# Early products behind the last head of a layer instead of between its last two heads

## The chip, the cores and the metric

The kernel runs on one core of one Trainium2 chip. The metric is the time on the device in microseconds, as the median of several executions. A core has TensorE (matrix products into PSUM), VectorE, ScalarE, GpSimd (here mostly the issuer of gathers by index) and SyncE (the issuer of plain transfers). They run at the same time and wait for each other through semaphores. Transfers run on 16 DMA engines.

## The reference

Two blocks are computed in sequence on 512 tokens of width 1024, in float32. Each mixes the tokens and then applies a feed-forward part that looks up experts by product keys, for tiles of 128 tokens:

```
q = (xb @ w_q).reshape(T, 8, 2, 128)                 # 8 heads, two halves
s = einsum('thpd,hpkd->thpk', q, sub_keys)           # 128 keys a half
sv, si = top_k(s, 16)                                # then the top 16 of 256 sums
gate = softmax(top_s)
u = expert_u[eidx];  act = gelu(einsum('thkd,td->thk', u, xb))
v = expert_v[eidx];  out = einsum('thk,thkd->td', gate * act, v)
```

Behind the first block's lookup come its last normalisation and the second block's own, and with their result the second block's mixing, whose first step is a product with `w_in_2` (columns for `b_gate`, `c_gate`, `v_conv`, `u_pool`). Behind the second block's lookup comes

```
gate = sigmoid(rms_norm(h, g_ple) @ w_ple_gate)
h = h + gate * (p @ w_ple_proj)
out = rms_norm(h, g_final)
```

## The kernel before

The lookup part is `peer(layer, ...)`, once for layer 0 (first block) and once for layer 1 (second block), written out for each engine. It goes over 4 tiles of 128 tokens with 8 heads each, so 32 heads (index `j`, `h = j % 8`) in a layer. For each head 16 experts per token are needed. GpSimd gathers for each rank one row of 1024 numbers for each of the 128 tokens from the first table (U, into `scr`, L644) and one from the second (V, into `ring`, L653). VectorE takes the dot products with U (L1894); ScalarE takes GELU (L1381) and spreads the weights (L1390); TensorE multiplies the V rows by the spread weights and sums them in PSUM (L1044, in `add_up(j)`).

`add_up` works in four blocks `b` of four ranks. Eight buffers `v_rows` hold V rows, so the ranks of block b use the buffers of block b - 2: the gather of a rank waits on the semaphore `v_used` for the row eight ranks earlier, and TensorE waits on `v_loaded`. The trace counts each float32 product as two instructions; a block is `x16` there and `x8` in the lists of order.

Each engine's program is one fixed order; nothing is scheduled at run time. `beside` is a dictionary from a head of the last tile (0 to 7) to work that an engine does behind this head. TensorE's `beside` in layer 0 holds the transposing products of tiles 0 to 2 for the norm "gm" (`tile_rows`, behind heads 2 to 4) and `early_products`: the first two pairs of output columns of the mixing, (`cc`, 0), (`cv`, 0), (`cc`, 1), (`cv`, 1), for the 384 tokens of the first three tiles (instructions `128x384`). The last tile's 128 tokens follow behind `peer` (`late`, `128x128`), after VectorE has added the last head's sum to X (L1909, L1911), the norms' squares (ScalarE L1211), roots (L1216) and the diagonal (VectorE L1546), and after `tile_rows("gm", 3)`.

In layer 1 it holds `tile_rows("gp", t)` and the gates of tiles 0 and 1 (`gates(0)` behind head 4, `gates(1)` in `second_gates`), 16 products of `128x512` each. Behind `peer` follow `p_cols()` (transposes of p, L1145, into the two PSUM banks 6 and 7 that the gates use too), `gates(2)`, `products(t)`, the last tile's rows, `gates(3)` and `products(3)`.

ScalarE's fixed order at the end of layer 1 is not part of the diff. Its sigmoids of `gates(1)` stand behind its part of `peer`, ahead of the last tile's square:

```
            gates(1)
            act.wait_ge(x_added, 1 + 2 * TT)
            tile_square("gp", TT - 1)
            tile_root("gp", TT - 1)
            for k in range(2):
                copy_out(pT[:, k, :], "pT", k).then_inc(emptied["A"], 1)
            gates(2)
```

Of the kernel before, what the change touches and what calls it, by code (L numbers as in the profile page):

```python
# [35 lines left out]
PH = 8  # L36
# [57 lines left out]
def chunk_number(name, col=0):  # L94
    return CHUNKS.index((name, col))
# [202 lines left out]
def build(nc, a, consts, inv_counts, out):  # L298
    jobs = plan_jobs()
    with ExitStack() as ctx:  # L300
# [29 lines left out]
        def at(base, off, *dims):  # L330
            n = int(np.prod(dims))
            v = base[:, off:off + n]
            if len(dims) == 1:
                return v
            if len(dims) == 2:
                return v.rearrange("p (a b) -> p a b", b=dims[1])
            return v.rearrange("p (a b c) -> p a b c", b=dims[1], c=dims[2])
# [153 lines left out]
        def empty(eng, *name):  # L491

            n = jobs.number(*name)
            eng.wait_ge(emptied[jobs.who[n]], jobs.rank[n])
# [181 lines left out]
        def _(pe):  # L676
# [20 lines left out]
            def tile_rows(name, t):  # L697

                i = DIAGS.index((name, t))
                pe.wait_ge(t_diag, i + 1)  # L700
                for half in range(2):
                    o = begin("nt", name, t, half)
                    for k in range(4):
                        c0 = (4 * half + k) * P
                        last = mm(o[:, k * P:(k + 1) * P], X[:, t, c0:c0 + P], tile_diag[:, i % 3, :], 0, 1)
                    last.then_inc(bank_ready, 1)
# [381 lines left out]
            def mix_products(o, c0, tokens):  # L1088
                for k in range(KT):
                    last = mm(o[:, tokens], w_in_2[:, k, c0:c0 + P], hT[:, k, tokens], k, KT)  # L1090
                return last
# [7 lines left out]
            begun = [("cc", 0, 0), ("cv", 0, CW), ("cc", 1, P), ("cv", 1, CW + P)]  # L1099

            def early_products(which):
                pe.wait_ge(w_q_in, 32)

                pe.wait_ge(s_copied, TT * PH)
                pe.wait_ge(idx_packed, TT * PH)
                pe.wait_ge(w_packed, TT * PH)
                empty(pe, "nt", "gm", TT - 2, 0)
                empty(pe, "nt", "gm", TT - 2, 1)
                for name, j, c0 in which:
                    mix_products(psum[jobs.bank[jobs.number(name, j)]], c0, early)  # L1110

            beside = {2 + t: (lambda t=t: tile_rows("gm", t)) for t in range(TT - 1)}
            beside[PH - 2] = lambda: early_products(begun[:2])
            beside[PH - 1] = lambda: early_products(begun[2:])
            peer(0, raw_keys.rearrange("p h s d -> p (h s) d"), "wo", w, "n1", beside)
            tile_rows("gm", TT - 1)
            all_empty(pe, "nt", "gm", TT - 1, 1)
# [56 lines left out]
                gates(1)  # L1174

            beside = {1 + t: (lambda t=t: tile_rows("gp", t)) for t in range(TT - 1)}
            beside.update({4: first_gates, 6: second_gates})
            peer(1, at(ring, (chunk_number("keys_2") % RING) * KT * CW, 2 * PH, P), "wo2", w, "gf", beside)
            p_cols()
            gates(2)  # L1180
# [897 lines left out]
```

## Time and profile before

| | |
|---|---|
| median of 3 runs | 3512.23 us (3511.88 to 3513.95) |
| profiled execution, its own time | 3511.46 us |
| its span in the trace | 3509.5 us |
| TensorE busy | 1965.3 us (56%) |
| VectorE busy | 2016.0 us (57%) |
| GpSimd busy | 2066.5 us (59%) |
| mean granted clock of TensorE | 0.725 of full |
| layer 0, last head's last block to the tile's rows | 1908.25 to 1921.92 us |
| layer 1, last head's last block to the end | 3443.64 to 3509.5 us |

Times in the trace are microseconds from the start of the span. "Busy" counts an engine's own instructions, not its waits; a gather on GpSimd is the 0.94 us in which it is issued, not the transfer. A row of the timeline merges instructions of one kind: its start, its length, the engine, the line of the program, what it writes and reads, how many, and in brackets the idle time before it and what ended that. The clock is TensorE's, as a share of its full 2.4 GHz; its two levels are 0.50 and 1.00.

### The profile page before, as it was taken

What the parts mean: (1) busy time and instruction counts of PE and PEld (TensorE: products, weight loads), DVE (VectorE), ACT (ScalarE), POOL (GpSimd) and SP (SyncE); (2) the same over time, 40 slices, a digit from 0 to 9 for tenths busy, and PEclk for the clock granted to TensorE, in tenths of its full rate; (3) what the DMA queues carried; (4) which work ended last, traced back from release to release, by engine and by line L of the source; (5) the groups of instructions that cost most, each with busy time, mean ns of one, the idle gap of its engine ahead of it and who ended that gap; (6) DMA issues with size and microseconds to landing.
All of it is one profiled execution on the core that took longest, in us unless ns stands there. A gap on an engine that the chain in (4) does not pass through costs nothing.

```text
span 3509.5 us, 30318 instructions
## 1 busy us (share of the span) xinstructions
PE 1965.3 (56%) x9949; PEld 939.4 (27%) x9949; DVE 2016.0 (57%) x4967; ACT 685.9 (20%) x1897; POOL 2066.5 (59%) x2098
## 2 busy tenths in 40 slices
PE   8998996444444444443446984444444444434457
PEld 3554653111221121121212452121211111112212
DVE  1244427666666666665762247666666666666632
ACT  3021223121112111122221022111111112121212
POOL 1313215777677767776773027777677677767660
PEclk9999798676666666666657996766666766666668
DMA  6212147999999999999998259999999999999992
GB/s 230 76 68 108 48 156 268 409 409 409 387 409 409 409 385 409 409 409 402 409 409 303 72 194 391 409 409 409 389 409 409 395 408 409 409 407 409 408 368 76
DMA packets 334191, 1168.08 MB, mean 333 GB/s; under 512 B 36026, under 2 KB 39380, under 8 KB 331732
## 3 DMA queue, kind: packets, MB, share of 16 engines
q0 software_dynamic: 294912, 1073.87, 77.3%
q1 hardware_dynamic: 39124, 92.27, 7.1%
q8 instruction: 81, 1.33, 0.2%
q14 instruction: 74, 0.61, 0.0%
HBM read 1163.92 MB, written 2.10 MB: 332 GB/s over the span
## 4 chain that ended last, share of the span: by engine, by line
DMA 31%; POOL 25%; PE 22%; issue 10%; DVE 5%; ACT 1%; POOLq 0%; DVEq 0%; ACTq 0%
PE banks L689 16%; POOL ring L653 15%; POOL scr L644 9%; DMA ring<-in_expert_v,idx_v 9%; DMA scr<-in_peer_down,idx 8%; DMA scr<-in_expert_u,idx 7%; DMA ring<-in_peer_up,idx_v 7%; PE banks L1044 5%; DVE scr L1894 2%; ACT hT L1211 0%; POOL ring L620 0%; DMA ring<-in_w_mod 0%; DVE const L1748 0%; ACT hT L1225 0%; POOL ring L617 0%
## 5 line engine op out<-in xcount | busy, mean ns | idle before, releaser
L1894 DVE CUSTOM_DVE_ANT_0 scr<-scr,banks 128x1024 f32<-128x1024 f32 x1024 | 1228.9, 1219 | 829.3 <-DMA scr<-in_expert_u,idx 410.0
L1044 PE MATMUL banks<-ring 128*32 128x512 f32 x4096 | 828.8, 952 | 1314.6 <-DMA ring<-in_expert_v,idx_v 660.8
L644 POOL DMA_INDIRECT scr<-in_expert_u,idx x512 | 485.4, 948 | 335.6 <-DVE idx L1870 154.9
L1044 PEld LDWEIGHTS banks<-ring 128*32 128x32 f32 x4096 | 163.3, 147 | 1726.1 <-issue 1707.4
L653 POOL DMA_INDIRECT ring<-in_expert_v,idx_v x512 | 480.5, 938 | 232.1 <-issue 136.6
L644 POOL DMA_INDIRECT scr<-in_peer_down,idx x512 | 486.3, 950 | 216.3 <-issue 135.1
L653 POOL DMA_INDIRECT ring<-in_peer_up,idx_v x512 | 480.7, 939 | 222.5 <-issue 139.6
L689 PE MATMUL banks<-ring,scr 128*128 128x128 f32 (+1 forms) x2112 | 313.9, 314 | 73.5 <-DVE X L1911 65.5
L689 PEld LDWEIGHTS banks<-ring,scr 128*128 128x128 f32 x2112 | 286.9, 219 | 92.0 <-DVE X L1911 66.1
L617 POOL TENSOR_TENSOR ring<-ring,silu 128x4096 f32<-128x4096 f32 x8 | 56.2, 7021 | 312.7 <-DMA ring<-in_w_mod 312.7
L689 PE MATMUL banks<-ring,hT 128*128 128x512 f32 x512 | 225.1, 598 | 1.8 <-DVE hT L1792 1.0
L1390 ACT ACTIVATE ring<-const,ring 128x32 f32<-128x32 f32 x1024 | 223.9, 307 | 2.1
L1366 ACT ACTIVATE ring<-banks 128x256 f32<-128x256 f32 x64 | 24.6, 384 | 683.4 <-PE banks L689 683.4
L1381 ACT ACTIVATE scr<-scr 128x16 f32<-128x16 f32 x64 | 13.8, 216 | 726.4 <-DVE scr L1894 726.3
L689 PE MATMUL banks<-scr 128*128 128x128 f32 (+5 forms) x524 | 131.9, 408 | 11.0 <-DVE scr L1666 6.9
L689 PEld LDWEIGHTS banks<-ring,hT 128*128 128x128 f32 x512 | 97.5, 192 | 120.3 <-issue 120.1
L689 PE MATMUL banks<-hT,scr 128*128 128x512 f32 (+3 forms) x336 | 118.0, 512 | 1.3 <-ACT hT L1225 1.3
L1001 PEld LDWEIGHTS banks<-ring,const 128*32 128x32 f32 x1024 | 39.9, 149 | 235.0 <-DVE ring L1900 154.6
L689 PEld LDWEIGHTS banks<-scr 128*128 128x128 f32 (+2 forms) x524 | 87.3, 224 | 54.9 <-issue 36.9
L1199 ACT ACTIVATE scr<-banks 128x512 f32<-128x512 f32 (+1 forms) x58 | 32.7, 567 | 316.7 <-PE banks L689 296.1
L1894 DVE DVE_READ_ACCUMULATOR2_ANT scr<- 128x1 f32 x1024 | 84.3, 82 | 0.0
L689 PE MATMUL banks<-hT,ring 128*128 128x512 f32 x192 | 83.2, 594 | 0.0
(211 smaller groups left out, 1957.9 us busy)
## 6 DMA issues: line engine op xcount, KB each, us to landing
ring<-in_w_mod SPq DMA_DIRECT2D x12, 2048.0 KB, 8.4
ring<-in_w_in SPq DMA_DIRECT2D x7, 2048.0 KB, 12.8
scr<-in_peer_w_q SPq DMA_DIRECT2D x1, 8192.0 KB, 27.7
scr<-in_peer_down,idx POOLq DMA_INDIRECT x512, 12.1
ring<-in_peer_up,idx_v POOLq DMA_INDIRECT x512, 11.9
scr<-in_w_q SPq DMA_DIRECT2D x1, 8192.0 KB, 23.4
scr<-in_expert_u,idx POOLq DMA_INDIRECT x512, 12.6
ring<-in_expert_v,idx_v POOLq DMA_INDIRECT x512, 12.2
```

The costliest lines, as they stand in the source:

```text
L617: nc.gpsimd.tensor_tensor(w, w, silu[:, :, 0:1].to_broadcast([P, KT, CW]), ALU.mult).then_inc(mod_step, 1)
L644: nc.gpsimd.indirect_dma_start(u_rows[:, k % SLOTS, :], None, table_u, bass.IndirectOffsetOnAxis(idx[:, n % IDX_SLOTS, k:k + 1], 0)).then_ ...
L653: nc.gpsimd.indirect_dma_start(v_rows[k % SLOTS], None, table_v, bass.IndirectOffsetOnAxis(idx_v[:, n % IDX_SLOTS, col_of(k):col_of(k) + 1 ...
L689: return nc.tensor.matmul(o, lhsT, rhs, start=(i == 0), stop=(i == n - 1))
L1001: last = nc.tensor.matmul(o[32 * s:32 * s + 32, c0:c0 + TOPK], e32, src[:, :, s], start=True, stop=True)
L1044: last = nc.tensor.matmul(psum[2 + c][32 * g:32 * g + 32, :], spread[:, n % 2, k, :], v_rows[k % SLOTS][:, c * CW:(c + 1) * CW], start=(h ...
L1199: return nc.scalar.activation(dst, src, ACT.Copy, scale=scale)
L1366: nc.scalar.activation(peer_qT[:, n % 2, :, :].rearrange("p a b -> p (a b)"), psum[4 + n % 2][:, 0:2 * P], ACT.Copy).then_inc(q_copied, 1)
L1381: nc.scalar.activation(gelu[:, n % 2, :], dots[:, n % 2, :], gelu_func).then_inc(gelu_done, 1)
L1390: nc.scalar.activation(spread[:, n % 2, k, :], e32, ACT.Copy, scale=packed_w[:, n % 2, col_of(k):col_of(k) + 1]).then_inc(spread_set, 1)
L1894: V.tensor_tensor_reduce(u_rows[:, k % SLOTS, :], u_rows[:, k % SLOTS, :], xn, 1.0, 0.0, ALU.mult, ALU.add, dots[:, n % 2, k:k + 1]).then_ ...
```

## The change

In layer 0 all four early products of the mixing now follow head 7, the last of the layer. Two of them stood between head 6 and head 7. In layer 1 the second pair of gates (`gates(1)`) follows head 7 and stood behind head 6. No instruction is added or removed, and no other engine's program changes.

```
-            beside[PH - 2] = lambda: early_products(begun[:2])
-            beside[PH - 1] = lambda: early_products(begun[2:])
+            beside[PH - 1] = lambda: early_products(begun)
             peer(0, raw_keys.rearrange("p h s d -> p (h s) d"), "wo", w, "n1", beside)
...
             beside = {1 + t: (lambda t=t: tile_rows("gp", t)) for t in range(TT - 1)}
-            beside.update({4: first_gates, 6: second_gates})
+            beside.update({4: first_gates, 7: second_gates})
```

TensorE at the end of layer 0, before: head 6's last block is the row of 8, head 7's four blocks are the row of 32, the early products are the `128x384`.

```order
L1001 MATMUL banks<-ring,const 32x16 x4
L1044 MATMUL banks<-ring 32x512 x8
L689 MATMUL banks<-hT,scr 128x384 x16
L1044 MATMUL banks<-ring 32x512 x32
L689 MATMUL banks<-hT,scr 128x384 x16
L689 MATMUL banks<-scr,X 128x128 x8
L689 MATMUL banks<-hT,scr 128x128 x32
L689 MATMUL banks<-hT,scr 128x512 x96
```

TensorE at the same place in the changed kernel.

```order
L1001 MATMUL banks<-ring,const 32x16 x4
L1044 MATMUL banks<-ring 32x512 x40
L689 MATMUL banks<-hT,scr 128x384 x32
L689 MATMUL banks<-scr,X 128x128 x8
L689 MATMUL banks<-hT,scr 128x128 x32
L689 MATMUL banks<-hT,scr 128x512 x96
```

The first 16 products have moved from ahead of head 7's four blocks to behind them, and directly ahead of the last tile's rows (`scr,X`) there are 32 instead of 16.

TensorE at the end of layer 1, before: again 8 and 32 are head 6's last block and head 7, L1145 the transposes of p; the `128x512` ahead of it are the second pair of gates.

```order
L1001 MATMUL banks<-ring,const 32x16 x4
L1044 MATMUL banks<-ring 32x512 x8
L689 MATMUL banks<-scr,hT 128x512 x16
L1044 MATMUL banks<-ring 32x512 x32
L1145 MATMUL banks<-const,scr 128x128 x8
L689 MATMUL banks<-scr,hT 128x512 x16
L689 MATMUL banks<-scr 128x512 x12
```

TensorE at the same place in the changed kernel.

```order
L1001 MATMUL banks<-ring,const 32x16 x4
L1044 MATMUL banks<-ring 32x512 x40
L689 MATMUL banks<-scr,hT 128x512 x16
L1144 MATMUL banks<-const,scr 128x128 x8
L689 MATMUL banks<-scr,hT 128x512 x16
L689 MATMUL banks<-scr 128x512 x12
L689 MATMUL banks<-scr,X 128x128 x8
```

The 16 gate products now stand between head 7 and the transposes of p.

ScalarE at the end of layer 1, in both kernels (the line numbers are those of before): L1390 spreads head 7's weights, L1491 are the sigmoids of a pair of gates, L1211 and L1216 the last tile's square and root, L1199 the copies of p.

```order
L1390 ACTIVATE ring<-const,ring 128x32 x16
L1491 ACT_TABLE_LOAD
L1491 ACTIVATE scr<-banks 128x512 x2
L1211 ACTIVATE hT,tstat<-X 128x8x128
L1216 ACT_TABLE_LOAD
L1216 ACTIVATE tstat<-tstat 128x1
L1199 ACTIVATE scr<-banks 128x512 x2
L1491 ACT_TABLE_LOAD
```

Nothing moved here; the second pair's sigmoids stand ahead of the square.

## Rows read from the trace of the kernel before

**Rows 1.** The page: span, then busy time, share and instructions.
```profile
span 3509.5 us, 30318 instructions
...
PE 1965.3 (56%) x9949; PEld 939.4 (27%) x9949; DVE 2016.0 (57%) x4967; ACT 685.9 (20%) x1897; POOL 2066.5 (59%) x2098
```

**Rows 2.** Timeline, TensorE, end of layer 0 (start, us, operation, idle before).
```profile
1862.10 3.64 PE L1044 MATMUL banks<-ring 128*32 128x512 f32 x16 [6.58 <-DMA ring<-in_peer_up,idx_v]
...
1880.61 10.59 PE L689 MATMUL banks<-hT,scr 128*128 128x384 f32 x32
1891.13 3.64 PE L1044 MATMUL banks<-ring 128*32 128x512 f32 x32
...
1908.25 3.32 PE L1044 MATMUL banks<-ring 128*32 128x512 f32 x16 [1.51 <-DMA ring<-in_peer_up,idx_v]
1911.50 10.59 PE L689 MATMUL banks<-hT,scr 128*128 128x384 f32 x32
1921.92 1.95 PE L689 MATMUL banks<-scr,X 128*128 128x128 f32 x16
...
1925.14 89.78 PE L689 MATMUL banks<-hT,scr 128*128 128x128 f32 x256 [1.26 <-ACT hT L1225]
```

**Rows 3.** Timeline, GpSimd, end of layer 0: single gathers.
```profile
1865.96 0.94 POOL L653 DMA_INDIRECT ring<-in_peer_up,idx_v  x1 [5.57 <-PE banks L1044]
...
1880.30 0.94 POOL L653 DMA_INDIRECT ring<-in_peer_up,idx_v  x1 [0.30 <-issue]
...
1885.27 0.94 POOL L653 DMA_INDIRECT ring<-in_peer_up,idx_v  x1 [0.30 <-issue]
...
1893.31 0.94 POOL L653 DMA_INDIRECT ring<-in_peer_up,idx_v  x1 [7.11 <-PE banks L1044]
...
1901.99 0.94 POOL L653 DMA_INDIRECT ring<-in_peer_up,idx_v  x1 [0.30 <-issue]
```

**Rows 4.** Timeline, TensorE, end of layer 1.
```profile
3412.34 14.30 PE L689 MATMUL banks<-scr,hT 128*128 128x512 f32 x32
3426.57 3.64 PE L1044 MATMUL banks<-ring 128*32 128x512 f32 x32
...
3443.64 3.62 PE L1044 MATMUL banks<-ring 128*32 128x512 f32 x16 [1.36 <-DMA ring<-in_expert_v,idx_v]
3447.20 1.09 PE L1145 MATMUL banks<-const,scr 128*128 128x128 f32 x8
3451.86 16.71 PE L689 MATMUL banks<-scr,hT 128*128 128x512 f32 x32 [3.57 <-ACT scr L1199]
```

**Rows 5.** Timeline, GpSimd, end of layer 1: single gathers.
```profile
3411.87 0.94 POOL L653 DMA_INDIRECT ring<-in_expert_v,idx_v  x1 [0.30 <-issue]
...
3416.85 0.94 POOL L653 DMA_INDIRECT ring<-in_expert_v,idx_v  x1 [0.30 <-issue]
...
3428.75 0.94 POOL L653 DMA_INDIRECT ring<-in_expert_v,idx_v  x1 [10.97 <-PE banks L1044]
...
3437.44 0.93 POOL L653 DMA_INDIRECT ring<-in_expert_v,idx_v  x1 [0.30 <-issue]
```

**Rows 6.** Timeline, VectorE and ScalarE at the two ends.
```profile
1911.71 1.23 DVE L1909 TENSOR_TENSOR banks<-banks,row_b 128x1024 f32<-128x1024 f32 x1 [42.86 <-PE banks L1044]
...
1920.26 0.29 DVE L1546 TENSOR_SCALAR scr<-const,tstat 128x128 f32<-128x128 f32 x1
...
3426.68 0.60 ACT L1491 ACTIVATE scr<-banks 128x512 f32<-128x512 f32 x1 [6.27 <-PE banks L689]
...
3448.66 1.06 ACT L1211 ACTIVATE hT<-X 128x1024 f32<-128x1024 f32 x1 [21.38 <-DVE X L1911]
```

**Rows 7.** Windows: length, engines' busy time, TensorE's clock, DMA share, GB/s.
```profile
1897.00:1898.00 1.00, 0.00 (x0) 0.00 (x0) 0.00 (x0) 0.00 (x0) 0.94 (x1) 0.73 0.86 279
...
3450.00:3451.00 1.00, 0.00 (x0) 0.00 (x0) 0.00 (x0) 1.00 (x1) 0.00 (x0) 0.76 0.00 0
...
3451.80:3457.50 5.70, 5.64 (x7) 2.48 (x8) 0.04 (x1) 1.78 (x3) 0.00 (x0) 0.51 0.00 0
```

## The prediction

> **What bounds the kernel now.** The page comes first: of a span of 3509.5 us TensorE is busy for 56% [rows 1], so it does not bound the whole, and a moved matmul costs nothing as such. What counts is where it lands: beside a transfer that TensorE waits for anyway, or in a stretch where TensorE sets the pace. So I read the end of each layer in order of time, TensorE's rows first, then GpSimd's, then the chain between the last head and what follows it.
>
> A head's products with the gathered rows come in four blocks of four rows (b0 to b3). There are eight row buffers, so b2's rows can be fetched only when b0 is used, and b3's when b1 is used. I call the last two heads of the layer head 6 and head 7 (of the last tile).
>
> Layer 0 [rows 2]: head 6's b3 ends at 1880.6; 32 early products' instructions follow for 10.5 us; then b0 and b1 of head 7 run back to back at 1891.13 (3.64 us for both), b3 runs at 1908.25, and at 1911.50 the second 32. The tile's rows go through at 1921.92 with no idle time ahead, and from 1925.14 TensorE is busy for 89.78 us on end. Layer 1 [rows 4] is the same with 14.2 us of gate products at 3412.34, b0 and b1 at 3426.57, b3 at 3443.64, then the transposes of p at 3447.20, 3.57 us idle, and the third pair of gates at 3451.86. GpSimd's rows [rows 3, 5] show what the first products cover: b0's last gather was issued at 1880.30, b1's at 1885.27 (layer 1: 3411.87 and 3416.85). The rows of b0 were on their way while TensorE multiplied.
>
> **The time from gather to block.** With no other traffic, from the start of a block's last gather to the block: 1901.99 to 1908.25, 6.26 us; 3437.44 to 3443.64, 6.20 us [rows 2 to 5]. I use 6.2. That it holds for b0 too is a choice: those gathers follow closely on the last ones of the other table, but b3's were the last of eight in a row 1.24 us apart (0.94 plus 0.30), which is the same load. From a block to the first gather into its buffers: 1862.10 to 1865.96, 3.86 us at half clock; 1891.13 to 1893.31, 2.18 at full.
>
> **Layer 0, the last head.** The 32 instructions go from before it to behind it. Without them b0 starts at 1880.30 + 6.2 = 1886.5, not 1891.13. TensorE idles 5.8 us before that. In such a gap the clock falls within 3.2 us of its start (its mean was 0.73 in the second from 1897, after the blocks that ended at 1894.8) [rows 7], so b0 and b1 run at half clock, 1.2 GHz, where before they ran at 2.4 GHz. b2's gathers start at 1886.5 + 3.86 = 1890.4. b1's rows are there at 1885.27 + 6.2 = 1891.5 and free their buffers at 1895.3; GpSimd comes free from b2's four gathers at 1890.4 + 4 x 1.24 = 1895.4. So b3's gathers start at 1895.4, the last at 1899.1, and b3 at 1905.3. Before it was 1908.25: **3.0 us gained** of the 10.5 that the stall lasted. The rest of the stall was round trip that b0 and b1 had to wait out in any case, plus two blocks that ran in half the time.
>
> **Layer 0, behind it.** All 64 instructions now stand between b3 and the tile's rows. The last tile's chain (scale, add, two squares and roots, the diagonal at 1920.26) starts at 1911.71 and needs 8.8 us from there [rows 6]; before, 10.4 us of products covered it. The added 10.5 us have nothing left to cover, and they run where TensorE has no idle time for the next 90 us [rows 2]. Their clock: before, products that followed b3 ran at full speed from the start (10.59 us), and b2 and b3 now come in the same rhythm. Sum of layer 0: 10.5 - 3.0 = **+7.5 us**.
>
> **Layer 1, the last head.** b0 at 3411.87 + 6.2 = 3418.1, its buffers free at 3421.9; b1 at 3416.85 + 6.2 = 3423.1, free at 3426.9, the same as GpSimd's 3421.9 + 4.96. b3's last gather starts at 3430.6 and b3 at 3436.8, where it was 3443.64: **6.8 us gained** of 14.2.
>
> **Layer 1, behind it.** The gates start at 3447.20 - 6.8 = 3440.4 and end at 3454.6. ScalarE takes the sigmoids of this pair in its fixed order ahead of the last tile's square. Before they were long done (the second at 3426.68), and the square waited for VectorE's add alone [rows 6]. Now it waits for them: the second half is out at 3454.7 + 0.6 = 3455.3, the square starts at 3455.4 instead of 3448.66. Behind it the root (with its table load of 1.28) and the copy of p stand as before: third gates 3.20 us after the square starts, at 3458.6, **+6.7 us** against 3451.86. All behind is one chain of TensorE's work with small steps of ScalarE and VectorE and moves along. The square waited for nothing but the gates' sigmoids: the old gap of 3.57 us is no cover, it is only filled and opened again behind the sigmoids.
>
> One thing may come back. The third gates ran at 0.51 of the clock for their first 5.7 us [rows 7] and took 16.71 us where the second pair took 14.30 [rows 4]: 2.4 us. The clock had fallen between 1.7 and 2.7 us into the idle time (transposes to 3448.3, a mean of 0.76 in the second from 3450 [rows 7]); after b1 of layer 0 it fell 2.2 to 3.2 us in. Now the second transposes must wait for the second sigmoid and run till 3455.9, and the third gates begin after 2.7 us of idle time. That is the very edge of both. I take half, -1.2.
>
> **Weighed against a rule.** The products between the heads stand in a wait for transfers, and the two blocks behind them take for 32 instructions the 3.64 us that 16 take elsewhere [rows 2]. The Trainium skill ("TensorE: Matmul & The Clock Gate", section "HAM oscillation — how this bites in real kernels") holds that waits for DMA between bursts throw the array back to the slow clock, and that it should be kept supplied through them; this speaks against the change. By it b0 and b1 lose what the sum has already taken from the rows, 1.7 us in each layer; without that loss the sum would be 9.6 instead of 13.0, so the trace agrees and its price is in.
>
> **Sum.** 7.5 + 6.7 - 1.2 = +13.0 us. The profiled execution took 3511.46 us, 0.8 below the median of 3512.23: 3512.23 + 13.0 = **3525.2 us**, 0.37% slower. The measurement tells about 0.2%, 7.0 us, from no change. SP's and GpSimd's own queues are not moved past anything: the loads that wait for the last tile's add start 3 us earlier, and TensorE did not wait for them before.
>
> **The rivals.**
> *The last head runs at GpSimd's issue rate.* If the round trip did not bind, 16 gathers would follow from 1880.30 - 3 x 1.24 = 1876.6 every 1.24 us, the last at 1895.2, b3 at 1901.4: 6.8 us gained in layer 0, 10.7 in layer 1 (3411.87 - 3.72 = 3408.15, and + 18.6 + 6.2 = 3432.95). Left: 3.7 + 2.8 = +6.5, 3518.7 us, within 0.2%. For it: GpSimd does issue b0 and b1 without a pause. Against: b2's first gather waits for b0's use in both layers [rows 3, 5], and eight buffers do not change. 4%.
>
> *The stall cost all it lasted (not slower).* In the order of time both sets of products stand at full length between two heads, with no idle time on either side; read so, taking them out gives back 10.5 and 14.2 us. Layer 0 comes to nothing (10.5 back, 10.5 added behind). Layer 1: the gates would end at 3447.2, the square start at 3448.0, 0.7 earlier, and with the clock kept 2.4 more: -3.1 us, 3509.1. It takes the place of my forecast once the two gains together pass about 16 us (13.0 - 7.0 = 6.0 over my 9.8). Against it are the round trips above. 3%. Even so it stays within 0.2%: I find no cover behind either last head that would make the kernel faster by 7 us; 2% for one I don't see.
>
> *Another clock.* If b0 and b1 still meet the full clock, 1.7 us (3.86 - 2.18) come off each layer, and 1.2 more if the third gates do: +8.4, 3520.6. If instead the moved products begin at half clock, as the third gates did, 2.4 us come on in each layer, and 1.2 if the third gates lose all: +19.0, 3531.2. 6% each; the direction stays.
>
> *My forecast*, +10 to +17: 79%.
>
> **Range and chances.** From 3519.5 (above the issue-rate case, below the fast clock) to 3530 (most of the slow clock). It leaves out the issue-rate case, the case that is not slower, and the far end of the slow clock. Slower by over 0.2%: 79 + 12 and the part of the issue-rate case that ends just over the bound, 0.92; within: 0.06; faster: 0.02.
>
> **What would show it.** In layer 0: b0 about 6.2 us behind its last gather and at half clock; b3 some 3 us earlier against head 6's end (24.7 us after it, where it was 27.6); then 64 instructions in 21 us with no gap before the tile's rows. In layer 1: b3 25.0 us after b0's last gather starts (before 31.8); ScalarE's square waiting for the sigmoids; the third gates 18.2 us after TensorE leaves b3 (before 4.7). I am wrong if b3 of head 7 moves up by 8 us or more, or if ScalarE squares the last tile ahead of the sigmoids.

## The result and the profile after

| | median | runs | ratio to before (95%) |
|---|---|---|---|
| before | 3510.28 us (3507.02 to 3513.95) | 10 | |
| changed | 3527.56 us (3518.66 to 3532.39) | 9 | 1.0047 (1.0037 to 1.0057) |

The change makes the kernel 0.47% slower, 16.5 us by the ratio. The prediction said 3525.2 us, 13.0 us more than the median known then. The profiled execution took 3526.77 us, 15.3 more than that of before, and so its trace stands for the difference. The page of the changed kernel shows the same number of instructions for TensorE, with a busy time 0.3 us from that of before, in a longer span:

```profile
span 3524.8 us, 30315 instructions
...
PE 1965.6 (56%) x9949; PEld 932.4 (26%) x9949; DVE 2016.0 (57%) x4967; ACT 685.8 (19%) x1897; POOL 2068.3 (59%) x2098
```

TensorE's timeline at the end of layer 0 in the changed kernel (start, us, operation, idle time before it). It answers to [rows 2]:

```profile
1885.63 3.64 PE L1044 MATMUL banks<-ring 128*32 128x512 f32 x16 [7.52 <-DMA ring<-in_peer_up,idx_v]
1890.67 3.64 PE L1044 MATMUL banks<-ring 128*32 128x512 f32 x16 [1.40 <-DMA ring<-in_peer_up,idx_v]
1899.60 3.64 PE L1044 MATMUL banks<-ring 128*32 128x512 f32 x16 [5.29 <-DMA ring<-in_peer_up,idx_v]
1906.19 3.64 PE L1044 MATMUL banks<-ring 128*32 128x512 f32 x16 [2.95 <-DMA ring<-in_peer_up,idx_v]
1909.76 22.02 PE L689 MATMUL banks<-hT,scr 128*128 128x384 f32 x64
1931.62 1.95 PE L689 MATMUL banks<-scr,X 128*128 128x128 f32 x16
```

Each block of head 7 now stands alone and waits for a transfer, where b0 and b1 had been one row. All four take 3.64 us. Behind b3 there are 64 products in one row of 22.02 us, and behind it, without idle time, the tile's rows. GpSimd's gathers, against [rows 3]: the last of b0, the first of b2 and the last of b3.

```profile
1879.20 0.94 POOL L653 DMA_INDIRECT ring<-in_peer_up,idx_v  x1 [0.30 <-issue]
...
1889.49 0.93 POOL L653 DMA_INDIRECT ring<-in_peer_up,idx_v  x1 [4.39 <-PE banks L1044]
...
1898.25 0.94 POOL L653 DMA_INDIRECT ring<-in_peer_up,idx_v  x1 [0.30 <-issue]
```

b0 starts 6.43 us after its last gather, b2's gathers 3.86 us after b0. From b0's last gather to b3 it is 26.99 us and was 27.95.

Layer 1, against [rows 4 and 5]: GpSimd's last gather of b0, then TensorE.

```profile
3425.10 0.94 POOL L653 DMA_INDIRECT ring<-in_expert_v,idx_v  x1 [0.31 <-issue]
...
3431.36 3.40 PE L1044 MATMUL banks<-ring 128*32 128x512 f32 x16 [7.43 <-DMA ring<-in_expert_v,idx_v]
3436.68 1.92 PE L1044 MATMUL banks<-ring 128*32 128x512 f32 x16 [1.92 <-DMA ring<-in_expert_v,idx_v]
...
3450.34 1.92 PE L1044 MATMUL banks<-ring 128*32 128x512 f32 x16 [1.78 <-DMA ring<-in_expert_v,idx_v]
3452.19 14.00 PE L689 MATMUL banks<-scr,hT 128*128 128x512 f32 x32
3466.03 0.60 PE L1144 MATMUL banks<-const,scr 128*128 128x128 f32 x4
3466.88 0.66 PE L1144 MATMUL banks<-const,scr 128*128 128x128 f32 x4 [0.25 <-ACT scr L1490]
3469.92 14.00 PE L689 MATMUL banks<-scr,hT 128*128 128x512 f32 x32 [2.38 <-ACT scr L1198]
```

From b0's last gather (3425.10) to b3 it is 25.24 us and was 31.77. The transposes of p are cut in two by a wait for a sigmoid. VectorE and ScalarE, against [rows 6]:

```profile
3452.38 1.23 DVE L1910 TENSOR_TENSOR X<-banks,X 128x1024 f32<-128x1024 f32 x1 [38.86 <-PE banks L1044]
...
3466.23 0.60 ACT L1490 ACTIVATE scr<-banks 128x512 f32<-128x512 f32 x1 [6.27 <-PE banks L689]
3466.72 1.05 ACT L1210 ACTIVATE hT<-X 128x1024 f32<-128x1024 f32 x1
...
3467.88 1.28 ACT L1215 ACT_TABLE_LOAD   x1
...
3469.28 1.07 ACT L1198 ACTIVATE scr<-banks 128x512 f32<-128x512 f32 x2
```

The square at 3466.72 follows straight on the second sigmoid. VectorE had added the last head's sum by 3453.61, so the square waited 13 us for the sigmoids alone.

The clock, against [rows 7] (length, engines' busy time, granted clock, DMA share, GB/s), at b0 of layer 0, at the start of its products, and at the third gates of layer 1:

```profile
1885.63:1889.40 3.77, 3.64 (x16) 0.64 (x16) 0.00 (x0) 0.00 (x0) 0.00 (x0) 0.50 1.00 400
...
1909.80:1912.00 2.20, 2.20 (x7) 1.29 (x5) 2.02 (x2) 0.00 (x0) 0.00 (x0) 0.50 0.00 0
1912.00:1931.60 19.60, 19.60 (x62) 11.54 (x61) 2.65 (x7) 3.98 (x7) 0.00 (x0) 1.00 0.96 346
```

```profile
3466.03:3469.90 3.87, 1.25 (x9) 0.78 (x7) 0.60 (x3) 3.64 (x7) 0.00 (x0) 1.00 0.00 0
3469.90:3483.70 13.80, 13.78 (x32) 6.19 (x33) 0.00 (x0) 2.33 (x3) 0.00 (x0) 1.00 0.00 0
```

b0 ran at half clock, as said. The products behind b3 did too for about 2 us, which the sum had left out (a rival had it). The third gates kept the full clock; of that the prediction had counted half.

### The profile page after: what moved, and what is told of

Read it like the earlier page. It is cut to its first block, busy times and chain, and to the rows that moved or that the text cites. A ratio compares the mean times of both kernels' runs of the same rounds, so it can differ in the third digit from the quotient of the medians.

```text
span 3524.8 us, 30315 instructions
## 1 busy us (share of the span) xinstructions
PE 1965.6 (56%) x9949; PEld 932.4 (26%) x9949; DVE 2016.0 (57%) x4967; ACT 685.8 (19%) x1897; POOL 2068.3 (59%) x2098
## 4 chain that ended last, share of the span: by engine, by line
DMA 30%; POOL 25%; PE 22%; issue 10%; DVE 5%; ACT 1%; POOLq 0%; DVEq 0%; ACTq 0%
PE banks L689 16%; POOL ring L653 15%; DMA ring<-in_expert_v,idx_v 10%; POOL scr L644 9%; DMA scr<-in_peer_down,idx 8%; DMA ring<-in_peer_up,idx_v 7%; PE banks L1044 6%; DMA scr<-in_expert_u,idx 6%; DVE scr L1893 2%; ACT hT L1210 0%; POOL ring L620 0%; DMA ring<-in_w_mod 0%; DVE const L1747 0%; ACT hT L1224 0%; POOL ring L617 0%
## 5 line engine op out<-in xcount | busy, mean ns | idle before, releaser
L689 PE MATMUL banks<-scr 128*128 128x128 f32 (+5 forms) x524 | 130.8, 406 | 11.1 <-DVE scr L1665 7.0
L689 PEld LDWEIGHTS banks<-ring,hT 128*128 128x128 f32 x512 | 97.2, 192 | 120.2 <-issue 120.0
## 6 DMA issues: line engine op xcount, KB each, us to landing
scr<-in_peer_w_q SPq DMA_DIRECT2D x1, 8192.0 KB, 27.5
scr<-in_peer_down,idx POOLq DMA_INDIRECT x512, 11.9
scr<-in_expert_u,idx POOLq DMA_INDIRECT x512, 12.3
```

The source lines that it names most:

```text
L689: return nc.tensor.matmul(o, lhsT, rhs, start=(i == 0), stop=(i == n - 1))
```

## Experiments

The same distances from ten traces, all in us. g is the start of b0's last gather of head 7, "rows" the start of the tile's rows in layer 0, "end" the end of the span. A changed part of a kernel is marked with *.

```
kernel               layer 0: g to b3, b3 to rows, g to rows | rows to g | layer 1: g to b3, b3 to end, g to end
before                        27.95    13.67       41.62       1489.9              31.77    65.9       97.6
layer 1 only *1               28.15    12.27       40.42       1490.8             *25.82    75.8      101.6
layer 0 only *0              *25.84    24.24       50.08       1493.6              30.18    65.5       95.6
changed *0 *1                *26.99    25.43       52.42       1493.5             *25.24    74.5       99.7
changed again *0 *1          *25.23    22.59       47.82       1492.6             *25.45    77.8      103.2
square first *0 *1           *26.31    24.25       50.56       1489.8             *25.93    73.5       99.4
left out *0 *1               *26.94    14.73       41.67       1494.4             *26.50    64.8       91.3
all ahead *0                 *38.85    10.92       49.77       1495.5              33.56    64.8       98.3
split *0 *1                  *23.79    12.28       36.07       1493.0             *24.58    64.0       88.6
split again *0 *1            *24.59    12.28       36.87       1489.5             *24.77    63.1       87.8
```

Equal programs differ by 1 to 5 us in a stretch, so only what comes back in several rows is read from this table.

### The change in layer 0 alone

```
-            beside[PH - 2] = lambda: early_products(begun[:2])
-            beside[PH - 1] = lambda: early_products(begun[2:])
+            beside[PH - 1] = lambda: early_products(begun)
...
             beside.update({4: first_gates, 6: second_gates})
```

> The change in layer 0 alone: all four early products behind head 7, the second pair of gates left behind head 6. Theory of round trips (the last head gains only what two round trips of gathers leave, and what is added behind it is paid in full): +7.5 us by the prediction's sum, up to +10.8 us as the changed kernel's trace has it from b0's last gather to the tile's rows; b3 of head 7 begins 25 to 27 us after b0's last gather (before 27.9). Rival, the stall cost all it lasted: 0 us. Rival, the layers are not independent: this and the change in layer 1 alone do not add up to the 16.5 us or so of both.

Measured: 3520.79 us against 3510.26, ratio 1.0025 (1.0016 to 1.0034), 8.8 us slower by the ratio (5.6 to 11.9). The stall did not cost what it lasted; that would have come to 0.

### The change in layer 1 alone

```
             beside[PH - 2] = lambda: early_products(begun[:2])
             beside[PH - 1] = lambda: early_products(begun[2:])
...
-            beside.update({4: first_gates, 6: second_gates})
+            beside.update({4: first_gates, 7: second_gates})
```

> The change in layer 1 alone: the second pair of gates behind head 7, layer 0 as before. Theory of round trips with the sigmoids ahead of the last tile's square: +5.5 us by the prediction's sum, +2 to +7 with what the clock may do; b3 of head 7 begins 25 us after b0's last gather (before 31.8), the square 0.1 us behind the second sigmoid. Rival, the stall cost all it lasted: -3 us. If something in the long middle of layer 1 caused part of the difference (the changed kernel's trace lost another 3.5 us between the layers' ends), this kernel shows none of that.

Measured: 3517.15 us against 3510.26, ratio 1.0020 (1.0011 to 1.0029), 7.0 us slower (3.9 to 10.2), where the rival of a stall that cost all it lasted had 3 us faster. 8.8 + 7.0 = 15.8, against 16.5 for both: no dependence between the layers shows within the intervals. TensorE's timeline of this kernel, from head 7's b3 on:

```profile
3435.61 3.25 PE L1044 MATMUL banks<-ring 128*32 128x512 f32 x16 [1.83 <-DMA ring<-in_expert_v,idx_v]
3438.78 14.00 PE L689 MATMUL banks<-scr,hT 128*128 128x512 f32 x32
3452.62 0.60 PE L1145 MATMUL banks<-const,scr 128*128 128x128 f32 x4
3453.47 0.66 PE L1145 MATMUL banks<-const,scr 128*128 128x128 f32 x4 [0.25 <-ACT scr L1491]
3456.51 14.00 PE L689 MATMUL banks<-scr,hT 128*128 128x512 f32 x32 [2.38 <-ACT scr L1199]
```

It is the order of the changed kernel: gates, a wait for the sigmoid, 2.38 us idle for the copy of p, third gates.

### The work left out

This kernel leaves out half of the early products of layer 0, and 14 of the 16 products of the second pair of gates, the other two being smaller.

```
-            beside[PH - 2] = lambda: early_products(begun[:2])
             beside[PH - 1] = lambda: early_products(begun[2:])
...
             def second_gates():
...
-                gates(1)
+                for n in range(2):
+                    o = begin("gate", 1, n)
+                    mm(o[:, 0:P], hT[:, 0, P:2 * P], w_ple[:, 0, 0:P], 0, 1).then_inc(bank_ready, 1)
```

> The kernel before, with the work that stood between heads 6 and 7 left out and put nowhere: two of the four early products of layer 0 are not computed, and each of the second pair's two gate products of layer 1 is one small product instead of eight large ones. It prices the stalls alone. Theory of round trips: 3.0 us in layer 0 and 6.8 in layer 1 (1.0 and 6.5 as the changed kernel's trace has it), -8 to -10 us together, although 25 us of TensorE's work are gone. Rival, the stall cost all it lasted: -24.7 us. Rival, the last head runs at GpSimd's issue rate: -17.5 us.

Measured: 3506.74 us against 3510.26, ratio 0.9985 (0.9976 to 0.9994), 5.3 us faster (2.1 to 8.4). About 24 us of TensorE's work are gone (10.6 in layer 0, 14.3 less the 1.1 of the two small products in layer 1) and 5 come back. Both rivals (24.7 and 17.5 us) fall far outside. The 5.3 us are less than the 8 to 10 expected, and the table says where. Layer 1 gives 6 us (91.3 against 95.6 to 98.3), but layer 0 gives nothing: from g to the rows it is 41.67 us, and before it was 41.62. b3 gained 1.0 us there, because the wait for it was long here too (1900.91 to 1908.74), and the products behind it began at half clock and took 11.32 us instead of 10.59. In the order of time (layer 0, TensorE) the work's place ahead of b0 stands empty, and head 7 goes at the pace of the changed kernel:

```profile
1888.30 3.64 PE L1044 MATMUL banks<-ring 128*32 128x512 f32 x16 [5.96 <-DMA ring<-in_peer_up,idx_v]
1893.35 3.59 PE L1044 MATMUL banks<-ring 128*32 128x512 f32 x16 [1.41 <-DMA ring<-in_peer_up,idx_v]
1902.21 3.64 PE L1044 MATMUL banks<-ring 128*32 128x512 f32 x16 [5.27 <-DMA ring<-in_peer_up,idx_v]
1908.74 3.64 PE L1044 MATMUL banks<-ring 128*32 128x512 f32 x16 [2.89 <-DMA ring<-in_peer_up,idx_v]
```

### One half ahead of b0, one between b1 and b2

```
+                        if j == N_HEADS - 1 and b in inside:
+                            inside[b]()
                         pe.wait_ge(spread_set, n * TOPK + QUADS * (b + 1))
...
-            beside[PH - 2] = lambda: early_products(begun[:2])
+            inside = {0: lambda: early_products(begun[:1]), 2: lambda: early_products(begun[1:2])}
...
-            beside.update({4: first_gates, 6: second_gates})
+            beside[4] = first_gates
+            inside = {0: lambda: second_gates(0), 2: lambda: second_gates(1)}
```

The first lines stand in `add_up`, ahead of block `b` of head 7. `second_gates(n)` computes one half (n) of the pair, 8 products. `inside` is handed to `peer` in both layers.

> The products that stood between heads 6 and 7 are cut in two: one half stays ahead of b0 of head 7 (5.3 us in layer 0, 7.1 in layer 1), the other goes between b1 and b2, the second wait for a round trip. Theory of round trips: the halves fit the two waits (5.8 us ahead of b0, 5 to 8 ahead of b2), keep the clock up, and nothing is added behind head 7: b3 4 us earlier in layer 0 and 7 us in layer 1, -11 us against before, more than with the work left out. Rival, every product ahead of the last block delays it by its length: no difference from before.

Measured: 3500.50 us against 3510.26, ratio 0.9975 (0.9964 to 0.9986), 8.8 us faster. The interval is 4.9 to 12.6 us; 11 had been expected. Nothing is left out here, and it is at least as fast as with the work left out. Layer 0, TensorE:

```profile
1877.31 5.43 PE L689 MATMUL banks<-hT,scr 128*128 128x384 f32 x16
1884.88 1.92 PE L1046 MATMUL banks<-ring 128*32 128x512 f32 x16 [2.15 <-DMA ring<-in_peer_up,idx_v]
1889.93 2.56 PE L1046 MATMUL banks<-ring 128*32 128x512 f32 x16 [3.12 <-DMA ring<-in_peer_up,idx_v]
1892.42 6.43 PE L689 MATMUL banks<-hT,scr 128*128 128x384 f32 x16
1898.79 1.92 PE L1046 MATMUL banks<-ring 128*32 128x512 f32 x16
1902.36 1.92 PE L1046 MATMUL banks<-ring 128*32 128x512 f32 x16 [1.65 <-DMA ring<-in_peer_up,idx_v]
1904.22 10.59 PE L689 MATMUL banks<-hT,scr 128*128 128x384 f32 x32
```

The halves (16 instructions) stand in the two waits. 2.15 us are still idle behind the first; b2 follows the second without a gap. All four blocks but b1 take 1.92 us, b1 2.56. b2 comes 20.22 us after b0's last gather, in the changed kernel 20.40, and b3 23.79 us where it was 26.99.

### ScalarE's square ahead of the sigmoids

The changed kernel, with this in ScalarE's program:

```
-            gates(1)
             act.wait_ge(x_added, 1 + 2 * TT)
             tile_square("gp", TT - 1)
             tile_root("gp", TT - 1)
+            gates(1)
```

> The changed kernel with ScalarE's order at the end of layer 1 swapped: the last tile's square and root come ahead of the second pair's sigmoids. Theory, the square waits for nothing but the sigmoids: square and root now run under the gates, and behind the second sigmoid only the copy of p is left, so the third gates start about 2.6 us earlier against b3 of head 7 (15.2 us behind its end, where the changed kernel has 17.7), and the kernel is 2 to 3 us faster than the changed one, so 13.5 to 14.5 us slower than before. Rival, the square waits for VectorE's add or something else: no difference.

Measured: 3521.14 us against 3510.73, ratio 1.0031 (1.0019 to 1.0042), 10.9 us slower than before (6.7 to 14.7), where 13.5 to 14.5 was expected. The changed kernel, timed beside it, was at 3524.93 and 1.0042. The medians differ by 3.8 us in the direction expected (2 to 3 us); the intervals overlap, so it is the trace that decides. TensorE and ScalarE:

```profile
3449.47 14.00 PE L689 MATMUL banks<-scr,hT 128*128 128x512 f32 x32
3463.30 0.60 PE L1144 MATMUL banks<-const,scr 128*128 128x128 f32 x4
3464.15 0.66 PE L1144 MATMUL banks<-const,scr 128*128 128x128 f32 x4 [0.25 <-ACT scr L1490]
3464.65 14.00 PE L689 MATMUL banks<-scr,hT 128*128 128x512 f32 x32
```

```profile
3450.93 1.06 ACT L1210 ACTIVATE hT<-X 128x1024 f32<-128x1024 f32 x1 [31.33 <-DVE X L1910]
...
3456.64 0.60 ACT L1490 ACTIVATE scr<-banks 128x512 f32<-128x512 f32 x1 [1.74 <-PE banks L689]
3463.50 0.60 ACT L1490 ACTIVATE scr<-banks 128x512 f32<-128x512 f32 x1 [6.27 <-PE banks L689]
3464.00 0.59 ACT L1198 ACTIVATE scr<-banks 128x512 f32<-128x512 f32 x1
```

From the start of the gates to the third gates it is 15.18 us; with the square behind the sigmoids it was 17.73, 17.73 and 17.90 in three traces. The 2.6 us of square, table load and root lie under the gates, and the 2.38 us of idle time are gone.

### All four early products ahead of head 7

```
-            beside[PH - 2] = lambda: early_products(begun[:2])
-            beside[PH - 1] = lambda: early_products(begun[2:])
+            beside[PH - 2] = lambda: early_products(begun)
```

> The opposite in layer 0: all four early products of the mixing between heads 6 and 7, none behind; layer 1 as before. Theory, what stands ahead of b0 beyond the 6 us round trip delays the last head by its length, and the last tile's chain of about 9 us needs cover: b3 of head 7 38 us after b0's last gather (before 28), then no products and 9 to 10 us without work, the tile's rows 50 us after the gather (before 41.6), +8.5 to +9.5 us. Rival, the chain needs no cover (it would be hidden behind something else): 0 us, since the products only change places.

Measured: 3523.16 us against 3510.73, ratio 1.0034 (1.0022 to 1.0046), 11.9 us slower (7.7 to 16.1), where 8.5 to 9.5 was expected. Layer 0, TensorE:

```profile
1877.28 20.91 PE L689 MATMUL banks<-hT,scr 128*128 128x384 f32 x64
1898.12 3.64 PE L1044 MATMUL banks<-ring 128*32 128x512 f32 x32
...
1915.71 1.92 PE L1044 MATMUL banks<-ring 128*32 128x512 f32 x16 [1.40 <-DMA ring<-in_peer_up,idx_v]
1926.63 3.78 PE L689 MATMUL banks<-scr,X 128*128 128x128 f32 x16 [9.00 <-DVE scr L1545]
```

b3 comes 38.85 us after the gather, 10.9 later than before, and behind it TensorE is idle for 9.00 us until the diagonal is there. The rows start 49.77 us after the gather, as expected (50). So the chain behind the last head is real and needs about as long as one set of 32 products; the change puts a second set behind head 7, where nothing is left to hide.

### The changed kernel again

> The changed kernel once more, for a second profile. If the 7.9 us from b3's last gather to b3 in layer 0 and the 3.5 us lost between the layers' ends belong to the change, they are here again; if they are scatter, b3 begins 25 to 26 us after b0's last gather and the stretch from the tile's rows of layer 0 to the last gather of b0 of layer 1 takes 1490 us, as in the kernel before.

No edit. Measured: 3524.93 us against 3510.73, ratio 1.0042 (1.0028 to 1.0056), 14.7 us slower. The 7.94 us from b3's last gather to b3 became 6.84, and b3 came 25.23 us after b0's last gather, as expected of scatter. The stretch between the layers took 1492.6 us, which is neither the 1490 of scatter nor quite the 1493.5 of the first trace. Over the ten traces it lies between 1489.5 and 1495.5, and one program, the split, shows 1493.0 and 1489.5. So scatter alone can make such a difference; that it makes this one is not shown. Two rows of layer 0 and the third gates:

```profile
1904.45 1.92 PE L1044 MATMUL banks<-ring 128*32 128x512 f32 x16 [2.15 <-DMA ring<-in_peer_up,idx_v]
1906.30 20.91 PE L689 MATMUL banks<-hT,scr 128*128 128x384 f32 x64
```

```profile
3466.60 15.46 PE L689 MATMUL banks<-scr,hT 128*128 128x512 f32 x32 [2.38 <-ACT scr L1198]
```

Here b3 met the full clock and so did all 64 products, 20.91 us instead of 22.02; in return the third gates took 15.46 us, not 14.00.

### The split again

> The kernel that places one half of the products ahead of b0 and the other between b1 and b2, once more beside other kernels. By the first timing it is 0.25% faster than before; it should be 8 to 11 us faster again.

Measured: 3498.99 us against 3510.73, ratio 0.9972 (0.9960 to 0.9984), 9.8 us faster, as expected (8 to 11). The gain repeats.

## Why the prediction was right

**The direction and the mechanism.** Both layers' last heads gained far less than their stalls had lasted, and what was added behind them was paid in full. The table sets the mean over traces with each part against the mean over traces without it. Layer 0: changed, changed again, layer 0 only and square first, against before and layer 1 only. Layer 1: changed, changed again and layer 1 only, against before, layer 0 only and all ahead.

| step | predicted | traces |
|---|---|---|
| b3 of layer 0 earlier | 3.0 | 28.05 - 26.09 = 2.0 (2 and 4 traces) |
| from b3 to the rows, longer | 10.5 | 24.1 - 13.0 = 11.1 (4 and 2) |
| layer 0, sum | +7.5 | 50.2 - 41.0 = +9.2 |
| b3 of layer 1 earlier | 6.8 | 31.8 - 25.5 = 6.3 (3 and 3) |
| from b3 to the end, longer | 12.3 | 76.0 - 65.4 = 10.6 |
| layer 1, sum | +5.5 | 101.5 - 97.2 = +4.3 |
| both | +13.0 | +13.5; timed +16.5 (13.0 to 20.0) |

"Longer" in layer 1 is 5.5 + 6.8 in the prediction's terms. Layer 0 cost 1.7 us more than predicted and layer 1 cost 1.2 less; that the two nearly cancel in the sum is luck, and the terms below say where each was off.

**The round trip.** b0 came 5.8 to 6.4 us behind its last gather (predicted 6.2) and at half clock (3.53 to 3.64 us) in all four traces of the changed layer 0. b1, which the prediction also had at half clock, took 3.64, 1.92, 1.92 and 2.53 us. This made no difference, since b3's gathers follow b2's with a pause of 0.30 to 0.38 us in all four. Idle time ahead of b0 is what the first products had covered. The rival that the last head runs at GpSimd's issue rate has fallen: b2's first gather waits for b0's use in every trace. So has the rival that the stall cost all it lasted: each layer alone is slower, clear of its 0 and -3 us.

One sign that the prediction named did not show: b3 24.7 us after head 6's end, before 27.6. It was 28.1, 26.4, 27.0 and 27.5 in the four traces, because head 6's own last block took 1.92 us there instead of 3.48 and so ended earlier. Against b0's last gather, on which the sum rests, b3 did come earlier.

The prediction took the 6.2 us as a figure of two rows and did not ask what fills them. The DMA share does: before, from b3's last gather on (1901.99), it was 0.98 to 1.00 until 1906.00, then 0.82 until 1907.30, and 0.08 in the last 0.95 us. Over the whole 6.26 us the transfers ran at 327 GB/s. That is 2.0 MB, an estimate from these two numbers, or the rows of nearly four gathers (all eight are 4.19 MB). So most of this wait is rows still moving, those of the three gathers ahead of the last one too, and not the answering time of a lone gather, which no run here shows.

**Mis-sized in layer 0: the transfer of b3.** Its 6.2 us were 6.26 and 6.56 where b2's gathers came after a pause of 7 us, as before, and 7.94, 7.09, 7.57, 6.84 in the changed layer 0 (pause of about 4 us) and 7.83 with the work left out. In the mean that is the 1 us by which the gain of 3.0 fell short. Where the time went can be seen in the changed kernel: the DMA share was 0.98 for the first 5.25 us behind b3's last gather, at 386 GB/s, and then 0.21, 0.04 and 0.06 in the next 2 us, before it fell to 0. A share of 0.06 is what one engine of 16 makes. So b3 waited for a few last rows while the engines as a whole were nearly idle; why these rows were late, no run here shows. A shorter pause alone does not do it: the splits, with pauses of 2.6 and 2.8 us ahead of b2's gathers and 1 us ahead of b3's, had 5.96 and 6.59. In layer 1, where b2's gathers also come sooner, it was 6.65, 6.71, 6.37 and 6.37, nearly as predicted, and once 7.95 in a layer 1 that was not changed ("all ahead"). Whether the 1 us belongs to the change or is scatter, and why layer 0 should differ, stays open.

**Mis-sized in both: the clock behind b3.** The sum had the moved products of layer 0 at full clock from the start. Three of four traces show 21.10 to 22.05 us for the 64, where 20.91 is the full clock, and b3 itself was 1.92 to 3.64 us long by its clock. Together the stretch grew by 11.1 us instead of 10.5. The third gates were the open half: 14.00, 14.00 and 15.46 us, where they took 16.71 before, 16.58 in layer 0 only and 15.70 in all ahead. In two of three traces the clock was kept through the 2.4 us of idle time; the -1.2 that was taken was -1.8 in the mean. These 0.6 us are a third of the 1.7 by which the stretch behind b3 in layer 1 came out shorter than predicted. Another 0.6 is b3's own length (2.9 us in the mean against 3.5), and some 0.4 the way from the gates to the third gates, 17.73, 17.73 and 17.90 us instead of 18.2. Against them stands a gain of 6.3 us in the last head instead of 6.8.

**The sigmoids ahead of the square** did what the sum said: the third gates started 3.20 us behind the square, and the swap of order took 2.6 us back. Only the start of the square was 0.2 us earlier than the sum had it: it came 0.49 us behind the start of the second sigmoid, which lasts 0.60.

**The rule that spoke against the change.** In the split kernels TensorE has work in both waits, and b0 and b2, the blocks behind the waits, take 1.92 or 1.93 us; between empty waits they take 3.26 to 3.64 in the changed layers. The Trainium skill ("TensorE: Matmul & The Clock Gate", section "HAM oscillation — how this bites in real kernels") holds that such waits bring the slow clock back and that a loop should be restructured so that TensorE stays warm. The trace agrees, with 1.3 to 1.7 us a block.

What is left: the timed 16.5 us is 3 more than the 13.5 of the grouped traces. The stretch between the layers took 1492.4 us in the mean of the four traces with the changed layer 0 and 1490.4 in the two without, which would be 2 of the 3. But the interval reaches down to 13.0 and this stretch scatters by up to 6 us from trace to trace, so whether it belongs to the change stays open.

## What to carry to other kernels

A stall in front of a block costs about what it exceeds the wait that would stand there anyway, not what it lasts; ask where the data is while the engine is busy with something else. Work with nothing waiting on it belongs in such waits, cut to their length: here 5 and 7 us pieces ahead of b0 and ahead of b2 made the kernel 9 to 10 us faster than before, where moving the whole behind made it 16.5 slower. Work placed at the end of a loop covers the chain that follows it only up to that chain's length, and on an engine with a fixed order its readers (here the sigmoids) may stand ahead of that very chain.

## What was not expected of the hardware

The same instructions meet the clock's rise at different places from one trace to the next: b3 of the changed layer 0 took 3.64, 2.43, 3.38 and 1.92 us in four traces, and the third gates of the changed layer 1 took 14.00 or 15.46. The granted clock is thus a term of 1 to 3 us at each layer's end that can be named but not placed. In the first timing the changed kernel's runs spread over 13.7 us and those of before over 6.9; nothing here shows whether the clock is the reason.

Head 6's last block stands ahead of everything that moved within its layer. It took 1.92 or 1.93 us in both layers of six traces (changed, changed again, layer 0 only, square first and the two splits) and 3.39 to 3.64 in both layers of the other four. In layer 0 only, layer 1 is not edited at all and its block is short too. The two kernels that were traced twice repeated their value. Whether the program decides it, and by what, stays open.
